# A down projection computed as a 2x2 block product in seven half-width products

**Profiler page.** One profiled execution on the slowest core, in us unless ns is written; L12 is line 12 of the kernel. 1 busy time (PEld: TensorE's weight loads), 2 busy tenths in 40 slices (PEclk: granted clock), 3 DMA queues, 4 the chain that ended last, 5 costly groups with the idle time before them and its releaser, 6 DMA issues.

```text
span 1203.2 us, 27497 instructions
## 1 busy us (share of the span) xinstructions
PE 1187.4 (99%) x10670; PEld 1032.8 (86%) x10670; DVE 795.1 (66%) x1232; ACT 546.6 (45%) x746; POOL 55.5 (5%) x80
## 2 busy tenths in 40 slices
PE   8999999999999999999999999999999999999996
PEld 7888888888888888888888888888888888888885
DVE  6689599678868756556565565655664555555686
ACT  7445545544546644443344433444343434343442
POOL 2122210000001100000000000000000000000000
PEclk9999999999999999999999999999999999999998
DMA  8775876756555765756656566565465656565551
GB/s 260 247 215 167 244 215 189 217 177 199 191 188 177 224 211 173 227 159 217 202 167 222 169 204 214 161 215 182 161 238 172 216 174 211 184 206 192 185 157 72
DMA packets 173255, 234.67 MB, mean 195 GB/s; under 512 B 10674, under 2 KB 111257, under 8 KB 172920
## 3 DMA queue, kind: packets, MB, share of 16 engines
q1 hardware_dynamic: 167728, 220.30, 57.4%
q0 software_dynamic: 3968, 11.89, 3.4%
q10 hardware_dynamic: 1504, 1.70, 0.4%
HBM read 226.89 MB, written 7.43 MB: 195 GB/s over the span
## 4 chain that ended last, share of the span: by engine, by line
PE 89%; DVE 6%; ACT 1%; issue 1%; DMA 1%; POOL 0%; ACTq 0%; DVEq 0%; POOLq 0%
PE acc L1523 28%; PE acc L1527 28%; PE acc L1525 28%; DVE lo L857 2%; ACT hi L553 1%; PE wrk L1674 1%; DMA raw<-in_w_out_dram 1%; DVE big L1048 1%; DMA big<-in_g_head_dram 1%; DVE mix L1112 0%; DVE xe L1163 0%; DVE hid L1303 0%; DVE state L1067 0%; POOL big L490 0%; PE wrk L1887 0%
## 5 line engine op out<-in xcount | busy, mean ns | idle before, releaser
L857 DVE SCALAR_TENSOR_TENSOR lo<-raw,hi 128x1024 f16<-128x1024 f32 x414 | 497.0, 1221 | 217.3 <-ACT hi L553 213.7
L1525 PE MATMUL acc<-nrm,hi 128*128 128x264 f16 x2296 | 633.7, 276 | 0.0
L1523 PE MATMUL acc<-nrm,hi 128*128 128x264 f16 x2296 | 633.7, 276 | 0.0
L1527 PE MATMUL acc<-nrm,lo 128*128 128x264 f16 x2296 | 633.7, 276 | 0.0
L553 ACT ACTIVATE hi<-raw 128x1024 f16<-128x1024 f32 x414 | 424.8, 1052 | 346.1 <-DMA raw<-in_w_gate_up_dram 132.8
L1523 PEld LDWEIGHTS acc<-nrm,hi 128*128 128x128 f16 x2296 | 224.9, 98 | 33.1 <-ACT xe L780 0.2
L1527 PEld LDWEIGHTS acc<-nrm,lo 128*128 128x128 f16 x2296 | 225.0, 98 | 32.7
L1525 PEld LDWEIGHTS acc<-nrm,hi 128*128 128x128 f16 x2296 | 225.0, 98 | 32.5
L1523 PE MATMUL acc<-big,hi 128*128 128x264 f16 x720 | 198.7, 276 | 0.0
L1525 PE MATMUL acc<-big,hi 128*128 128x264 f16 x720 | 198.7, 276 | 0.0
L1527 PE MATMUL acc<-big,lo 128*128 128x264 f16 x720 | 198.7, 276 | 0.0
(11 more groups left out here) (304 smaller groups left out, 727.7 us busy)
## 6 DMA issues: line engine op xcount, KB each, us to landing
raw<-in_w_gate_up_dram SPq DMA_DIRECT2D x352, 256.0 KB, 3.9
raw<-in_w_down_dram SPq DMA_DIRECT2D x88, 512.0 KB, 4.6
raw<-in_w_in_dram SPq DMA_DIRECT2D x80, 512.0 KB, 4.6
raw<-in_w_out_dram SPq DMA_DIRECT2D x32, 512.0 KB, 4.6
raw<-in_w_ple_gate_dram SPq DMA_DIRECT2D x32, 512.0 KB, 4.7
state<-in_state_hgrn_dram POOLq DMA_DIRECT2D x8, 512.0 KB, 6.1
out_new_hgrn_sample_dram<-state POOLq DMA_DIRECT2D x8, 512.0 KB, 5.0
xe<-in_x_prompt_dram SPq DMA_DIRECT2D x2, 1024.0 KB, 7.8
```

The lines of the kernel that those rows point to most:

```text
L857: stt(lo[:, st.hl_slot(j), :], raw[:, st.raw_slot(j), :], WSCALE, hi[:, st.hl_slot(j), :], ALU.mult, ALU.subtract).then_inc(lo_done, 1)
L1523: mm(out, wh, x_hi[:, kt, :], start=first, stop=False)
L1525: mm(out, wh, x_lo[:, kt, :], start=False, stop=False)
L1527: last = mm(out, wl, x_hi[:, kt, :], start=False, stop=final)
```

**Timings so far.**

| what | value |
|---|---|
| median of 3 runs | 1206.81 us |
| the profiled execution's span | 1203.2 us |
| TensorE (PE) busy | 1187.4 us, 99% |
| VectorE (DVE) busy | 795.1 us, 66% |
| ScalarE (ACT) busy | 546.6 us, 45% |
| GpSimd (POOL) busy | 55.5 us, 5% |
| chain that ended last, PE share | 89% |
| 865 to 1099 us, inside the down projection: PE, DVE, ACT, POOL busy | 234.00, 127.21, 93.36, 0.00 us |
| the same stretch: matmuls recorded | 2083 |
| high part of one block on ScalarE (L553), mean | 1052 ns |

**Task.**

```python
gu = _rmsnorm(h, g_ffn) @ w_gate_up
h = h + (jax.nn.silu(gu[..., :D_FF]) * gu[..., D_FF:]) @ w_down      # D_FF = 5632, D_MODEL = 2048
e = _rmsnorm(p_l @ w_ple, g_ple)
h = h + jax.nn.sigmoid(h @ w_ple_gate) * e
```

**Modification.** The down projection becomes 8 groups of 256 output columns with 11 blocks each; a block is 4 tiles of 128 weight rows by 256 columns. In 7 of the 11 blocks a 2x2 block product (two halves of the weight rows, two 128-column halves of the output, two 132-token halves) is taken as seven products of 132 tokens instead of eight. Such a block is split in two items: "left" (three quarters of it, straight from the raw slot) and "sums" (three combinations of its quarters that GpSimd writes in float32, and one quarter copied along with them). The token side's four combinations are made on GpSimd during the FFN stage. Each group has three PSUM banks; two groups alternate between six. At a group's end ScalarE copies one product out, and VectorE combines the seven, adds them to h and writes the parts for the gate. The raw ring stays at 4 slots; a slot of a seven-product block is free once the low part of its "sums" is done.

```diff
-S_DOWN = Stage(S_FFN, 4, FT // BLOCK_KT, vstep=24)
-S_GATE = Stage(S_DOWN, 4, 8, after_pad=True, narrow=True)
...
+        self.items = [(g, j, part) for g in range(groups) for j in range(self.bpg)
+                      for part in (("left", "sums") if self.fast(j) else ("plain",))]
...
+    def split_through(self, r):
+
+        g, j = divmod(r, self.bpg)
+        return self.b0 + self.item(g, j, "sums" if self.fast(j) else "plain") + 1
...
+DOWN_FAST = 7
+FAST_FFN = 2 * DOWN_FAST
+DOWN_AHEAD = 6
+S_DOWN = Strassen(S_FFN, 8, (7, 0, 1, 8, 2, 3, 9, 4, 5, 6, 10), DOWN_FAST)
+S_GATE = Stage(S_DOWN, 4, 8, narrow=True)
+HALF_TOK = TOK // 2
+RIGHT = {"R21": 0, "R22": 1, "R11": 2, "T1": 3, "T3": 4, "T2": 5, "T4": 6}
...
+        sums = (big[:, FXW + 2 * FDW:FXW + 2 * FDW + 1024], xe[:, KT * TOK:KT * TOK + 1024])
...
+        def down_bank(g, n):
+
+            return ps[:, (0, 1, 2)[n] if g % 2 else (4, 6, 7)[n]]
...
-            with sp.Fori(0, S_DOWN.groups) as i:
-                for j in range(S_DOWN.bpg):
-                    load(S_DOWN, i, j, std(w_down)(i, j))
+            for r in range(S_DOWN.raws):
+                g, j = divmod(r, S_DOWN.bpg)
+                if r < RAW_SLOTS:
+                    sp.wait_ge(lo_done, S_FFN.b_end - RAW_SLOTS + r + 1)
+                else:
+                    sp.wait_ge(lo_done, S_DOWN.split_through(r - RAW_SLOTS))
+                k, s = 4 * S_DOWN.order[j], S_DOWN.raw_slot(r)
+                sp.dma_start(raw[:, s, :].rearrange("p (k n) -> p k n", k=4), w_down[:, k:k + 4, g * 256:(g + 1) * 256])\
+                    .then_inc(landed[s], 16)
...
+            def right_sums(i):
+                pool.wait_ge(acc_free, S_FFN.tile(i, 4))
+                nc.gpsimd.tensor_tensor(t1, r12, r11, ALU.subtract).then_inc(t_chain, 1)
+                nc.gpsimd.tensor_tensor(t3, r12, r22, ALU.add)
+                pool.wait_ge(t_chain, i * 2 + 1)
+                nc.gpsimd.tensor_tensor(t2, t1, r22, ALU.add).then_inc(t_chain, 1)
+                pool.wait_ge(t_chain, i * 2 + 2)
+                nc.gpsimd.tensor_tensor(t4, r21, t2, ALU.subtract).then_inc(t_ready, 1)
...
+            for r in range(S_DOWN.raws):
+                g, j = divmod(r, S_DOWN.bpg)
+                if not S_DOWN.fast(j):
+                    continue
+                c, s = S_DOWN.sums_before(g, j), S_DOWN.raw_slot(r)
+                if c >= 2:
+                    pool.wait_ge(lo_done, S_DOWN.b0 + [n for n, it in enumerate(S_DOWN.items) if it[2] == "sums"][c - 2] + 1)
+                pool.wait_ge(landed[s], 16 * S_DOWN.landed(r))
+                w = raw[:, s, :].rearrange("p (a q n) -> p q a n", a=2, q=4)
+                l12, l11, l21 = w[:, 0], w[:, 2], w[:, 3]
+                to = sums[c % 2].rearrange("p (q a n) -> p q a n", q=4, a=2)
+                nc.gpsimd.tensor_tensor(to[:, 0:2], l21.unsqueeze(1).to_broadcast([P, 2, 2, P]), w[:, 1:3], ALU.subtract)\
+                    .then_inc(sum_chain, 1)
+                pool.wait_ge(sum_chain, 2 * c + 1)
+                nc.gpsimd.tensor_tensor(to[:, 2], l11, to[:, 0], ALU.subtract).then_inc(sum_chain, 1)
+                pool.wait_ge(sum_chain, 2 * c + 2)
+                nc.gpsimd.tensor_tensor(to[:, 3], l12, to[:, 2], ALU.subtract).then_inc(sum_done, 1)
...
+                if part == "sums":
+                    c = S_DOWN.sums_before(g, j)
+                    act.wait_ge(sum_done, c + 1)
+                    src = sums[c % 2]
...
+                if part == "left":
+                    src, dst = (x.rearrange("p (a x) -> p a x", a=2)[:, :, 0:3 * P] for x in (src, dst))
+                act.wait_ge(used, S_DOWN.b0 + n - HL_SLOTS + 1)
+                nc.scalar.activation(dst, src, ACT.Copy, scale=WSCALE).then_inc(hi_done, 1)
...
+            def take_p1(g):
+                act.wait_ge(used, S_DOWN.b0 + (g + 1) * S_DOWN.per_group)
+                act.wait_ge(e_rstd if g == 0 else down_sum, max(g, 1))
+                nc.scalar.activation(d32[:, 0:HALF_TOK], down_bank(g, 0)[:, 2 * HALF_TOK:3 * HALF_TOK], ACT.Copy)\
+                    .then_inc(p1_ready, 1)
...
+            def evac_down(g):
+                dve.wait_ge(used, S_DOWN.b0 + (g + 1) * S_DOWN.per_group)
+                ht = HALF_TOK
+                h1, h2, h12 = h_all[:, 2 * g, :], h_all[:, 2 * g + 1, :], h_all[:, 2 * g:2 * g + 2, :].rearrange("p k t -> p (k t)")
+                u2, u4, u3, u5 = a32[:, 0, 0:ht], d32[:, ht:2 * ht], d32[:, 2 * ht:3 * ht], d32[:, 3 * ht:4 * ht]
+                bank0, bank1, bank2 = (down_bank(g, n) for n in range(3))
+                stt(h2, bank1[:, 0:TOK], C_FF, h2, ALU.mult, ALU.add)
+                dve.wait_ge(p1_ready, g + 1)
+                link(tt(u2, d32[:, 0:ht], bank1[:, 2 * ht:3 * ht], ALU.add))
+                link(tt(d32[:, ht:3 * ht].rearrange("p (q t) -> p q t", q=2), u2.unsqueeze(1).to_broadcast([P, 2, ht]),
+                        bank2[:, 0:2 * ht].rearrange("p (q t) -> p q t", q=2), ALU.add))
+                tt(u5, u3, bank2[:, 0:ht], ALU.add)
+                stt(h1, bank0[:, 0:TOK], C_FF, h1, ALU.mult, ALU.add).then_inc(down_free, 1)
+                dve.wait_ge(down_free, g + 1)
+                stt(h12, d32, C_FF, h12, ALU.mult, ALU.add).then_inc(down_sum, 1)
+                dve.wait_ge(down_sum, g + 1)
+                nh, nl = (x[:, 2 * g:2 * g + 2, :].rearrange("p k t -> p (k t)") for x in (n_hi, n_lo))
+                ts(nh, h12, HSCALE, None, ALU.mult).then_inc(down_chain, 1)
+                dve.wait_ge(down_chain, g + 1)
+                stt(nl, h12, HSCALE, nh, ALU.mult, ALU.subtract).then_inc(n_ready, 1)
+            def scale_e(k):
+                tt(e_all[:, k, :], e_all[:, k, :], rstd_bc, ALU.mult).then_inc(e_ready, 1)
+            at = AHEAD
+            for g in range(S_DOWN.groups):
+                upto = (g + 1) * S_DOWN.per_group + DOWN_AHEAD
+                while at < min(upto, len(S_DOWN.items)):
+                    split_down(at)
+                    if at % S_DOWN.per_group in (9, 12):
+                        scale_e(2 * g + (at % S_DOWN.per_group == 12))
+                    at += 1
+                if g == S_DOWN.groups - 1:
+                    for j in range(AHEAD):
+                        split(S_GATE, 0, j)
+                evac_down(g)
...
+            PLACE = {"P2": (0, 0), "P3": (0, 1), "P1": (0, 2), "P4": (1, 0), "P6": (1, 2), "P5": (2, 0), "P7": (2, 1)}
+            def product(g, name, wh, wl, group, right, start, stop):
+                bank, at = PLACE[name]
+                out = down_bank(g, bank)[:, at * HALF_TOK:(at + 1) * HALF_TOK]
+                cols = slice(RIGHT[right] * HALF_TOK, (RIGHT[right] + 1) * HALF_TOK)
+                mm(out, wh, fx_hi[:, group, cols], start=start, stop=False, skip_group_check=True)
+                mm(out, wh, fx_lo[:, group, cols], start=False, stop=False, skip_group_check=True)
+                return mm(out, wl, fx_hi[:, group, cols], start=False, stop=stop, skip_group_check=True)
+            def fast_block(g, j):
+                u = S_DOWN.order[j]
+                for part, products in (("left", (("P2", 0, "R21"), ("P4", P, "T4"), ("P1", 2 * P, "R11"))),
+                                       ("sums", (("P5", 0, "T1"), ("P7", 2 * P, "T3"), ("P6", 4 * P, "T2"), ("P3", 6 * P, "R22")))):
+                    n = S_DOWN.item(g, j, part)
+                    pe.wait_ge(lo_done, S_DOWN.b0 + n + 1)
+                    wh, wl = hi[:, S_DOWN.hl_slot(n), :], lo[:, S_DOWN.hl_slot(n), :]
+                    for a in range(2):
+                        for name, at, right in products:
+                            cols = slice(at + a * (4 * P if part == "left" else P), at + a * (4 * P if part == "left" else P) + P)
+                            last = product(g, name, wh[:, cols], wl[:, cols], 2 * u + a, right,
+                                           start=name == "P5" and a == 0 and j == 1,
+                                           stop=name in ("P1", "P5", "P6", "P7") and a == 1 and j == S_DOWN.bpg - 2)
+                    last.then_inc(used, 1)
...
+                if g >= 2:
+                    pe.wait_ge(down_free, g - 1)
+                elif g == 1:
+                    pe.wait_ge(acc_free, S_FFN.t_end)
+                else:
+                    pe.wait_ge(drained["dve"], drain_of("hb")[1])
+                for j in range(S_DOWN.bpg):
+                    if S_DOWN.fast(j):
+                        fast_block(g, j)
+                    else:
+                        plain_block(g, j)
```

More of the change, by code:

```diff
@@ L132, with __init__, fast, raw_slot @@
 S_FFN = Stage(S_PLE, DFF // 256, 8, dmas=2)
-S_DOWN = Stage(S_FFN, 4, FT // BLOCK_KT, vstep=24)
-S_GATE = Stage(S_DOWN, 4, 8, after_pad=True, narrow=True)
+class Strassen:
+    def __init__(self, prev, groups, order, n_fast):
+        self.groups, self.order, self.n_fast, self.bpg = groups, order, n_fast, len(order)
+        self.b0, self.v0, self.t_end, self.a_end = prev.b_end, prev.v_end, prev.t_end, prev.a_end
```

(183 more changed lines are left out.)

12 lines of the change are left out of this document (6 added, 6 removed).

**Effect.** The edit cost 4.5% of the run time.

The kernel after takes 1260.38 us (median of 4 runs, 1259.57 to 1261.71), against 1206.2 us before in the same comparison: ratio 1.0454, 95% interval [1.0439, 1.0469], 54 us slower. The profiled execution's span is 1259.1 us.

A forecast was written before the change was run, and what follows sets the result against it. TensorE bounds the kernel before; the change saves it about 16 us, but the four-slot ring's cycle of 31.5 to 32.5 us per group against 29.7 makes TensorE wait, lengthening the stage about 8 us: 1215 us, range 1192 to 1232.

The forecast's parts named there:

- The direction: Whole kernel: slower, chance 0.60, against 0.32 faster and 0.08 within 0.2%.
- TensorE's share: Down projection: 0.057 us per 132-token product, a group 27.6 us, 2.1 us less, about 16 us over eight groups.
- its other side: Down projection: sums nearer 2.8 us, faster loads, ring keeps up, TensorE stays the bound, 1191 us; chance of faster 0.32.
- The ring of four slots: Down projection's raw slots: four sums 14.4 us, two loads 9.5, splitting 4.9, group's end about 3.5; cycle 31.5 to 32.5.
- the group's end: VectorE's end of each group: 2,640 elements in eight steps, about 4 us, delaying the low parts behind it.
- blocks in hand: Down projection's start: they cover part of the first groups, with the stage lengthening by about 8 us.
- VectorE's durations: Down projection's splits: low part 1.22 us as before, high part estimated at VectorE's length.
- a range for GpSimd's time: GpSimd rows of the kernel before: 0.82 to 1.02 us for 264 elements.
- a block's sums: GpSimd in the down projection: 1,024 elements per block, about 3.6 us; seven of them 25 us of a 27.6 us group.

**Why the prediction was wrong.**

**What was forecast.** Slower, 1215 us within 1192 to 1232 us. Measured: 1260.4 us. The direction came out, and for a reason that the forecast had: the wait for the sums alone makes the kernel slower. The size missed by 45 us and lies far outside the range, because the larger cost was not in the forecast.

**The main cause.** While GpSimd makes the weight sums, reading SBUF, VectorE's splits into low parts take longer, so that VectorE bounds the down projection. With the same GpSimd work running but nobody waiting for it, the kernel took 1257.7 us, VectorE busy 35.95 of the 36.12 us of a group of 256 output columns. With that work taken out the kernel took 1190.1 us, and of a group's 27.7 us VectorE was busy 23.4 and TensorE all.

**TensorE's share: right.** A 132-token product was put at 0.057 us and a group at 27.6 us, 16 us less over the stage. Without GpSimd's work the group measured 27.73 us and the kernel 1190.1 us, 15 us under the kernel before. The forecast named 1191 us as its other side, in case the sums kept up with the four raw slots; that time was reached only by taking the sums away.

**The ring of four slots: right in kind and nearly in size.** The forecast counted loads, four sums of 3.6 us, splits and the group's end into a cycle of 31.5 to 32.5 us through the four raw slots. With a delay of 3.85 us per block in place of the sums, and no traffic, a group took about 31 us and the kernel 1219.2 us. The agreement is in part luck: the chain through a group of that kernel held three to four delays, and one or two loads of 3.3 to 8.5 us together where the forecast had 9.5 (two loads of 4.6 us are 9.2), so longer delays and shorter loads partly cancelled. From the cycle to the time the forecast went too low: 1.8 to 2.8 us a group are 14 to 22 us over eight groups, and it kept 8 of them, as the first groups would be covered by blocks in hand. The delay alone cost 14 us; and in the kernel after, eight groups at 7.1 us more make 57 us, of which 54 came about, so little was covered.

**The step that failed: VectorE's durations were taken over unchanged.** The forecast put the low part at the 1.22 us of before. It worked with a range for GpSimd's time, and took 3.6 us for a block's sums, but did not ask what GpSimd does to VectorE. The low part of 1024 elements rose from 1.22 to 1.75 us, and the one of 768 from 0.95 to 1.49 us after the change (1.65 us with GpSimd at work and nobody waiting for it). VectorE's work per group, not stated as a bound at all, went from 23.4 us without the sums to 32.9 us. The chain through a group of the kernel after held one load, the sums of two blocks instead of four (9.2 us), and 23 us of VectorE; so the group took 36.8 us in place of the forecast 32. Two smaller terms were mis-sized too: a block's sums took 4.3 us, as GpSimd is held up in turn, and the group's end, put at 4 us "at the low part's rate" (its 2,640 elements come to 3.1 us at that rate), took 3.7 us without GpSimd's work and 4.5 us after the change.

**Why the rows of before hid it.** The stage that changes had GpSimd idle (0.00 us busy). The one place where GpSimd did arithmetic was the normalisation ahead of the FFN. There most of VectorE's instructions had an input in PSUM, and beside those GpSimd took 0.69 to 0.76 us for 264 elements. Where it met a low part it took 1.10 to 1.47 us, so the spread of its times was the sign of it. VectorE's side hardly showed it: the low parts there kept 1.21 to 1.23 us, and another instruction rose from 0.42 to 0.52 us (timeline before: start us, us):

```profile
382.34 0.75 POOL L542 TENSOR_TENSOR nrm<-a,nrm 128x264 f16<-128x264 f32 x1 [96.64 <-ACT nrm L790]
...
391.29 1.21 DVE L857 SCALAR_TENSOR_TENSOR lo<-raw,hi 128x1024 f16<-128x1024 f32 x1
...
391.58 1.47 POOL L542 TENSOR_TENSOR nrm<-a,nrm 128x264 f16<-128x264 f32 x1 [1.65 <-ACT nrm L790]
```

**What to carry to other kernels.**

Work moved to GpSimd next to a busy VectorE is not free: price it as time of both engines. Here some 31 us of sums per group on GpSimd made VectorE's 23.4 us of work per group into 36.1 us when nobody waited for them, and with the wait the 2 us that TensorE saved per group became a loss of 7. Before such a change, ask which VectorE instructions read only SBUF, add a share of GpSimd's time to them (here 13 us for 31), and see whether the sum still fits under the bound. And follow a new step around the ring of buffers: a slot held 3.85 us longer per block, without any traffic, cost 29 us here (1219.2 us against 1190.1).

**What the runs showed of the hardware.**

Beside GpSimd's sums most of VectorE's instructions that read only SBUF stretch in fixed amounts: the scaling of 264 elements goes from 0.43 to 0.95 us, a low part of 1024 elements from 1.22 to 1.75 us, some to 2.29 us, steps of about 0.53 us. At a group's end the amounts differ: after the change two instructions of 528 elements took 0.4 us more each, and a third, which reads only SBUF too, nothing. GpSimd is held up as well: its operation of 256 elements takes 0.73 us beside VectorE instructions with an input in PSUM, and up to 1.6 us otherwise. Instructions with an input in PSUM do not stretch (0.428 and 0.429 us for the same one with and without traffic). Nor does VectorE beside memsets, which only write: with 25 small ones per block the low part stayed at 1222 ns, and in the kernel before two large ones (0.97 and 1.83 us, from 36.03 us) ran beside low parts that stayed at 1.22 us.

The Trainium skill, "SBUF — State Buffer", "Who interferes with whom", says that a VectorE instruction with two SBUF inputs contends with a GpSimd instruction that reads SBUF, and not with one that only writes it. The traces agree on both halves: 1747 ns beside the sums against 1222 without them, and 1222 beside the memsets. The Trainium skill, "SBUF — State Buffer", "SBUF: two separate sides", says: "The shared pair is an **exclusive lock**, not a bandwidth split". The fixed steps fit a wait rather than a shared rate: 0.53 us is about the difference between GpSimd's shortest operations of 512 and 256 elements (1.27 and 0.73 us), so the estimate is that a step is its time for 256 elements. That this is the mechanism is argued from the durations and was not isolated.

The slowed TENSOR_SCALAR (435 to 844 ns) reads one SBUF tensor only. It did 528 elements in 435 ns, while a two-input instruction of that size takes 708 ns, so it ran at a higher rate; having one input did not spare it.
